# Fox, band and mixture-of-experts step: experts 0 and 1 picked from normed rows in chunk order, slot lists made on TensorE

### What does this kernel compute?

```python
def hier_moe(h, w_r1, b_r1, w_r2, b_r2, w_g, w_u, w_d):
    ...
    grp = jnp.argmax(l1, axis=-1)
    ...
    top_v, top_i = lax.top_k(jax.nn.softmax(l2g, axis=-1), TOP_K_INNER)
    top_v = top_v / jnp.sum(top_v, axis=-1, keepdims=True)
    eid = grp[:, None] * EXPERTS_PER_GROUP + top_i
    gate = jnp.sum(jax.nn.one_hot(eid, N_EXPERTS, dtype=jnp.float32)
                   * (wg[:, None] * top_v)[..., None], axis=1)
    y = jnp.zeros((B * S, Dm), jnp.float32)
    for e in range(N_EXPERTS):
        a = jax.nn.silu(x @ w_g[e]) * (x @ w_u[e])
        y = y + gate[:, e:e + 1] * (a @ w_d[e]).astype(jnp.float32)
    return y.astype(h.dtype).reshape(B, S, Dm)
```

### Which lines change?

- The rows after the last norm are written in chunk order (`norm_rows`), into three buffers of their own. The one-hot products for experts 0 and 1 take these rows as stationary operand and give the picked rows already transposed; the PSUM copy and the eight transposes are left out. The 24 products are 128 columns wide, where six of 512 columns were before; they start tile by tile.
- The first gate product needs the first half of the picked channels at its start and the second half from its fifth chunk on.
- The slot lists for the first round come from one-hot products on TensorE (`slot_lists`), which stand between the first gate and the first up product. The scatter to HBM and the load back run only if later rounds are needed.
- The rank count uses bfloat16 operands; the one-hot rows for the picking are made ahead of the copies of the ranks; the gate values are worked out later.
- Rank r of expert e goes to slot (17 r + 31 e) mod 64; before, it was a stride of 4 slots that was the same for every expert.
- The clearing of the gather buffers and two index constants move ahead of the last norm on GpSimd.

The diff, cut to its core (declarations of tiles and semaphores, the constants and the later rounds are left out):

```diff
...
+STRIDE, BACK, TURN = 17, 49, 31
+assert STRIDE * BACK % SLOTS == 1 and NTOK <= 512
...
         moh = route[:, 96:288].rearrange("p (k t e) -> p k t e", k=2, t=TILES)
-        mboth = route[:, 288:384].rearrange("p (t e) -> p t e", t=TILES)
+        mboth = route[:, 288:336].bitcast(BF16).rearrange("p (t e) -> p t e", t=TILES)
         posb = sb("posb", [P, TILES, NE])
-        reached = route[:, 384:504].rearrange("p (a g) -> p a g", a=2 * TILES)
-        in_16 = route[:, 504:510]
-        in_64 = route[:, 510:516]
-        kprod = route[:, 516:612].rearrange("p (t e) -> p t e", t=TILES)
-        sixteens = sb("sixteens", [P, ROUNDS * 4])
+        turned_rank = route[:, 624:630].bitcast(I32)
+        whole_rank = route[:, 630:636].bitcast(I32)
+        expert_turn = last_place[:, :, :].rearrange("p t e -> p (t e)")
+        kprod = route[:, 528:624].rearrange("p (t e) -> p t e", t=TILES)
+        key_of = route[:, 336:528].rearrange("p (k t e) -> p k t e", k=2, t=TILES)
+        in_slot = [[pT[:, a:a + SLOTS] for a in row] for row in ((1280, 1344, 1024), (1088, 0, 528))]
...
         in_place = pT[:, 640:640 + TILES * 2 * SLOTS].rearrange("p (t e s) -> p t e s", t=TILES, e=2)
-        last_place = sb("last_place", [P, TILES, 2])
...
             store(o["mem_v_p"][0, 0].rearrange("(b p) h d -> p b (h d)", p=P), mv, mk_stored)
+            pool.wait_ge(mk_stored, 32)
+            pool.memset(xg[:, :, :], 0.0)
+            pool.iota(slot_step, pattern=[[BACK, 2 * SLOTS]], base=0, channel_multiplier=0).then_inc(slot_step_ready, 1)
...
                 rsqrt(N_FFN + t)
+                if t == 0:
+                    step(pool.memset(idx_all[:, ROUNDS * NE:], 0))
+                    pool.iota(row_of.rearrange("p (r e) -> p r e", r=ROUNDS), pattern=[[2 * SLOTS * NE, ROUNDS], [2, NE]], base=0,
+                              channel_multiplier=2 * NE, allow_small_or_imprecise_dtypes=True).then_inc(row_of_ready, 1)
                 pool.wait_ge(hn_ready, N_FFN + t + 1)
-                store(hn_d[OFF[t]:OFF[t] + ROWS[t], :], hn[0:ROWS[t], (N_FFN + t) % 2, :], hn_stored[t])
+                store(hn_d[OFF[t]:OFF[t] + ROWS[t], :], rows_n[t][0:ROWS[t], :], hn_stored[t])
...
                 pool.wait_ge(hn_stored[t], 16)
-            pool.wait_ge(mk_stored, 32)
-            pool.memset(xg[:, :, :], 0.0)
-            step(pool.memset(idx_all[:, ROUNDS * NE:], 0))
-            pool.iota(row_of.rearrange("p (r e) -> p r e", r=ROUNDS), pattern=[[2 * SLOTS * NE, ROUNDS], [2, NE]], base=0,
-                      channel_multiplier=2 * NE, allow_small_or_imprecise_dtypes=True).then_inc(row_of_ready, 1)
-            pool.wait_ge(slot_ready, 1)
-            pool.wait_ge(slot_zeroed, 16)
-            for t in range(TILES):
-                for k in range(2):
-                    pool.indirect_dma_start(
-                        out=slot_d, out_offset=bass.IndirectOffsetOnAxis(ap=slot[0:ROWS[t], k, t:t + 1], axis=0),
-                        in_=tokid[0:ROWS[t], t:t + 1], in_offset=None).then_inc(slot_stored, 16)
-            pool.wait_ge(slot_stored, 16 * 2 * TILES)
-            for half in range(2):
-                pool.dma_start(idx_all[half * SLOTS:(half + 1) * SLOTS, 0:ROUNDS * NE].rearrange("p (r e) -> p r e", r=ROUNDS),
-                               slot_d.rearrange("(r p e) a -> p r (e a)", p=SLOTS, e=NE)).then_inc(idx_in, 16)
-            pool.wait_ge(idx_in, 32)
...
+            pool.wait_ge(idx_ready, 1)
...
             rows_out(NE - 4, 0)
+            pool.wait_ge(slot_ready, 1)
...
             with pool.If(most > SLOTS):
+                pool.wait_ge(slot_zeroed, 16)
+                for t in range(TILES):
+                    for k in range(2):
+                        pool.indirect_dma_start(
+                            out=slot_d, out_offset=bass.IndirectOffsetOnAxis(ap=slot[0:ROWS[t], k, t:t + 1], axis=0),
+                            in_=tokid[0:ROWS[t], t:t + 1], in_offset=None).then_inc(slot_stored, 16)
+                pool.wait_ge(slot_stored, 16 * 2 * TILES)
+                for half in range(2):
+                    pool.dma_start(idx_all[half * SLOTS:(half + 1) * SLOTS, NE:ROUNDS * NE].rearrange("p (r e) -> p r e", r=ROUNDS - 1),
+                                   slot_d.rearrange("(r p e) a -> p r (e a)", p=SLOTS, e=NE)[:, 1:, :]).then_inc(idx_in, 16)
+                pool.wait_ge(idx_in, 32)
+                pool.wait_ge(y_row_ready, 2)
...
+            def norm_rows(t):
...
+                square(N_FFN + t, xres[0:ROWS[t], t, :])
+                if t == 1:
+                    act.wait_ge(mk_stored, 32)
+                act.wait_ge(rstd_done, N_FFN + t + 1)
+                act.activation(rows_n[t][0:ROWS[t], :].rearrange("p (c q) -> p c q", c=C),
+                               xres[0:ROWS[t], t, :].rearrange("p (q c) -> p c q", c=C), ACT.Copy,
+                               scale=rstd[0:ROWS[t], 2 * (N_FFN + t):2 * (N_FFN + t) + 1]).then_inc(hn_ready, 1)
...
             for t in range(TILES):
-                if t == 2:
-                    act.wait_ge(hn_stored[0], 16)
...
                     a_out(act, "co", t, half)
-                norm(N_FFN + t, xres[0:ROWS[t], t, :])
+                norm_rows(t)
...
-            a_in(act, "route")
-            for t in range(TILES):
-                act.wait_ge(hn_stored[t], 16)
-            act.wait_ge(rows_picked, 1)
-            act.activation(picked[:, 0:512], pS[1][:, 0:512], ACT.Copy).then_inc(picked_copied, 1)
+            act.wait_ge(hn_stored[0], 16)
...
             bank = take_a("pos")
-            mm(bank[:, 0:NE], stri[:, :], mboth[:, 0, :], start=True, stop=True)
+            mm(bank[:, 0:NE], stri_b[:, :], mboth[:, 0, :], start=True, stop=True)
...
                 after = bank[:, NE * (t + 1):NE * (TILES + 1)].rearrange("p (a e) -> p a e", e=NE)
-                mm(after, ones[:, :], mboth[:, t, :].unsqueeze(1).to_broadcast([P, TILES - t, NE]), start=t == 0, stop=False)
+                mm(after, ones_b[:, :], mboth[:, t, :].unsqueeze(1).to_broadcast([P, TILES - t, NE]), start=t == 0, stop=False)
             for t in range(1, TILES):
-                mm(bank[0:ROWS[t], NE * t:NE * t + NE], stri[0:ROWS[t], 0:ROWS[t]], mboth[0:ROWS[t], t, :], start=False, stop=False)
-            mm(bank[:, NE * TILES:NE * (TILES + 1)], ones[0:ROWS[2], :], mboth[0:ROWS[2], 2, :], start=False, stop=True).then_inc(a_ready, 1)
+                mm(bank[0:ROWS[t], NE * t:NE * t + NE], stri_b[0:ROWS[t], 0:ROWS[t]], mboth[0:ROWS[t], t, :], start=False, stop=False)
+            mm(bank[:, NE * TILES:NE * (TILES + 1)], ones_b[0:ROWS[2], :], mboth[0:ROWS[2], 2, :], start=False, stop=True).then_inc(a_ready, 1)
...
-                pe.wait_ge(in_place_ready, 1)
-                for half in range(2):
-                    cs = slice(half * 512, half * 512 + 512)
+                for t in range(TILES):
+                    pe.wait_ge(in_place_ready, t + 1)
+                    pe.wait_ge(hn_ready, N_FFN + t + 1)
+                    src = rows_n[t][0:ROWS[t], :].rearrange("t (c p) -> t c p", c=C)
+                    which = in_place[0:ROWS[t], t, :, :].rearrange("p e s -> p (e s)")
+                    for half in range(2):
+                        for c in range(4):
+                            last = mm(pTr[half][:, c * P:(c + 1) * P], src[:, 4 * half + c, :], which, start=t == 0 and c == 0, stop=t == TILES - 1 and c == 3)
+                        if t == TILES - 1:
+                            last.then_inc(xt_ready, 1)
...
+            def slot_lists():
...
+                pe.wait_ge(in_slot_ready, 1)
+                for k in range(2):
                     for t in range(TILES):
-                        last = mm(pS[1][:, cs], in_place[0:ROWS[t], t, :, :].rearrange("p e s -> p (e s)"),
-                                  xres[0:ROWS[t], t, cs], start=t == 0, stop=t == TILES - 1)
-                    last.then_inc(rows_picked, 1)
-                pe.wait_ge(picked_copied, 2)
-                src = picked.rearrange("s (p c) -> s c p", c=C)
-                for half in range(2):
-                    for c in range(4):
-                        last = nc.tensor.transpose(pTr[half][:, c * P:(c + 1) * P], src[:, 4 * half + c, :], ident[:, :])
-                    last.then_inc(xt_ready, 1)
+                        for half in range(2):
+                            last = mm(pS[1][half * SLOTS:(half + 1) * SLOTS, 0:NE], in_slot[k][t][0:ROWS[t], :], key_of[0:ROWS[t], k, t, :],
+                                      start=k == 0 and t == 0, stop=k == 1 and t == TILES - 1)
+                last.then_inc(idx_turned, 1)
...
                 pe.nop().then_inc(pe_passed, 1)
-                src = xg[:, b, :].rearrange("s (p c) -> s c p", c=C)
+                src = xg[:, b, :].rearrange("s (c p) -> s c p", c=C)
...
                 if x == 0:
-                    pe.wait_ge(xe_ready, 2 if picked else n + 1)
+                    pe.wait_ge(xe_ready, n + 1)
...
```

(108 more changed lines are left out.)

### What did one profiled run look like?

One profiled execution on the slowest core, in us unless ns is written; L12 is line 12 of the kernel. 1 busy time (PEld: TensorE's weight loads), 2 busy tenths in 40 slices (PEclk: granted clock), 3 DMA queues, 4 the chain that ended last, 5 costly groups with the idle time before them and its releaser, 6 DMA issues.

```text
span 855.7 us, 12393 instructions
## 1 busy us (share of the span) xinstructions
PE 763.5 (89%) x5086; PEld 462.8 (54%) x5086; DVE 199.0 (23%) x500; ACT 119.2 (14%) x284; POOL 113.3 (13%) x204
## 2 busy tenths in 40 slices
PE   5999999999999999899999998894999888888884
PEld 3677665556745656365555554553565545545441
DVE  2002343236432254521111110110111111101107
ACT  3111221114212233000000000000000000000002
POOL 2110000100011001412112121111121211211030
PEclk9999999999999998799999999997999999999997
DMA  9965973240077425289999999999999999999982
GB/s 263 365 244 174 340 250 104 90 170 1 19 279 293 155 99 184 103 350 383 406 419 421 404 413 422 411 400 405 421 421 410 424 417 423 420 423 422 424 341 95
DMA packets 58856, 261.08 MB, mean 305 GB/s; under 512 B 13735, under 2 KB 30143, under 8 KB 46096
## 3 DMA queue, kind: packets, MB, share of 16 engines
q1 hardware_dynamic: 49904, 244.54, 72.7%
q0 software_dynamic: 7712, 15.68, 5.2%
q10 hardware_dynamic: 1184, 0.04, 0.1%
HBM read 248.32 MB, written 24.45 MB: 319 GB/s over the span
## 4 chain that ended last, share of the span: by engine, by line
PE 62%; DMA 29%; DVE 5%; issue 2%; ACT 0%; POOL 0%; SPq 0%; DVEq 0%; POOLq 0%; ACTq 0%
DMA ring<-in_w_exp_gate 16%; PE pA L1534 14%; PE pA L1094 12%; PE pS L1561 7%; PE pA L1100 7%; DMA ring<-in_w_exp_up 5%; DMA ahead<-in_w_exp_gate 4%; PE pA L1117 3%; PE pS L1548 2%; DMA ring<-y_d,slot 2%; PE pTr L1521 1%; DMA ring<-in_w_in 1%; PE pS L1506 1%; PE pS L1183 1%; PE pA L1127 1%
## 5 line engine op out<-in xcount | busy, mean ns | idle before, releaser
L1534 PE MATMUL pA<-ring,zone 128*64 128x256 f32 x1536 | 178.3, 385 | 28.4 <-DMA ring<-in_w_exp_up 12.9
L1534 PEld LDWEIGHTS pA<-ring,zone 128*64 128x64 f32 x1536 | 115.0, 138 | 91.9 <-issue 24.1
L1561 PE MATMUL pS<-ring,zone 128*64 128x512 f32 x384 | 87.7, 598 | 14.1 <-DVE zone L1998 13.3
L1094 PE MATMUL pA<-hT,ring 128*128 128x320 f32 x320 | 88.1, 434 | 1.6 <-DVE hT L1668 1.2
L1987 DVE TENSOR_TENSOR zone<-zone,pA 128x256 f32<-128x256 f32 x32 | 13.5, 421 | 271.2 <-ACT zone L1002 271.2
L1094 PEld LDWEIGHTS pA<-hT,ring 128*128 128x128 f32 x320 | 60.0, 190 | 26.0 <-DVE hT L1668 1.4
L1534 PE MATMUL pA<-ahead,zone 128*64 128x256 f32 x512 | 60.4, 390 | 9.8 <-DMA ahead<-in_w_exp_up 8.8
L1009 ACT ACTIVATE zone<-pS 128x512 f32<-128x512 f32 x32 | 19.1, 597 | 325.2 <-PE pS L1561 325.2
L1561 PEld LDWEIGHTS pS<-ring,zone 128*64 128x64 f32 x384 | 25.9, 136 | 58.0 <-issue 42.2
L1534 PEld LDWEIGHTS pA<-ahead,zone 128*64 128x64 f32 x512 | 37.6, 140 | 32.8 <-DMA ahead<-in_w_exp_up 14.2
L1998 DVE COPY zone<-pS 128x256 f32<-128x256 f32 x32 | 13.6, 424 | 137.0 <-PE pS L1548 137.0
(11 more groups left out here) (302 smaller groups left out, 727.2 us busy)
## 6 DMA issues: line engine op xcount, KB each, us to landing
ring<-in_w_exp_gate SPq DMA_DIRECT2D x24, 2048.0 KB, 34.4
ring<-in_w_exp_up SPq DMA_DIRECT2D x24, 2048.0 KB, 34.9
ring<-in_w_exp_down SPq DMA_DIRECT2D x24, 2048.0 KB, 33.9
ahead<-in_w_exp_gate SPq DMA_DIRECT2D x8, 2048.0 KB, 30.0
ahead<-in_w_exp_up SPq DMA_DIRECT2D x8, 2048.0 KB, 35.0
ahead<-in_w_exp_down SPq DMA_DIRECT2D x8, 2048.0 KB, 36.7
ring<-in_w_in SPq DMA_DIRECT2D x6, 2048.0 KB, 14.0
y_d<-zeros SPq DMA_DIRECT2D x1, 8192.0 KB, 43.3
```

Of the source, the lines that this page charges most:

```text
L1094: last = mm(bank[:, 0:n], w[:, c, m * P:(m + 1) * P], xT[:, c, 0:n], start=c == 0, stop=c == C - 1)
L1534: last = mm(pA[b][half * SLOTS:(half + 1) * SLOTS, x * HF:(x + 1) * HF], xeT[:, b, c, :], w[:, c, half * HF:(half + 1) * HF], start=c == 0 ...
L1561: last = mm(pS[b][half * SLOTS:(half + 1) * SLOTS, 0:512], aT[:, b, f, :], w[:, f, half * 512:(half + 1) * 512], start=f == 0, stop=f == F ...
```

### How long did it take before?

| what | value |
|---|---|
| median of the measured runs | 856.88 us |
| the profiled execution, its own time | 857.51 us |
| its span in the profile | 855.7 us |
| TensorE busy | 763.5 us (89%) |
| VectorE, ScalarE, GpSimd busy | 199.0, 119.2, 113.3 us |
| HBM read, written | 248.32 MB, 24.45 MB |
| chain that ended last | PE 62%, DMA 29%, DVE 5%, issue 2% |

### Faster or slower?

The kernel now needs 1.5% less time.

The kernel after takes 845.0 us (median of 4 runs, 844.0 to 845.93), the kernel before 857.67 us in the same comparison (855.93 to 859.97). The ratio is 0.9852, with a 95% interval of 0.9829 to 0.9876: 12.7 us or 1.5% faster. The profiled execution took 845.24 us, with a span of 843.2 us against 855.7.

What follows compares the result with a forecast made beforehand. The stream of expert weights, restarting when the first gate product is done, was taken as the bound; 1.85 - 0.3 + 2.65 made 4.2 us earlier, with up to 1 us from row spread: 852.3 us, range 848.0 to 856.0.

Steps and rivals of the forecast that it cites:

- the reason named first: Whole kernel: the stream of expert weights sets the end, so what counts is how much earlier the first gate product ends.
- a restart 4.2 us earlier: Chain up to the first gate product: it ends 4.2 us earlier, summed as 1.85 - 0.3 + 2.65.
- up to 1 us: Weight stream and last gather: a more even spread of rows over the DMA engines may give up to 1 us.
- I keep the 10.17 us, since the clock was at 0.50: Picking of rows for experts 0 and 1: same column work at the 1.2 GHz clock, so still 10.17 us.
- The step up to the start of the picking: Ahead of the picking: 0.95 us from starting after two one-hot operations, about 0.9 from moved VectorE operations and bfloat16 rank product.
- From the picking to the first gate product: Copy, transposes and gain took 2.95 us; with the first half's scaling beside the last picks, 2.65 us less.
- the 0.3 us left for the rest: Between the picking's end and the first gate product: 0.3 us remains of the former 2.95.
- The 0.3 us for more weight loads: Picking: 24 products of 128 columns instead of 6 of 512 cost 0.3 us more for weight loads.
- a mean rate of 410 to 422 GB/s: Weight stream: it already ran at 410 to 422 GB/s, so there is little to win.
- The way to the other side: Narrow products keep 1.2 GHz longer: picking 14 us, first gate product 7, 860 us with slot lists; slower had chance 0.07.
- 1.5 had been put down: Behind the first gate product: slot lists add about 1.5 us to TensorE, where it has slack.

### Why was the prediction wrong in size?

The kernel became faster, as forecast, and for the reason named first: what bounds it is the stream of expert weights, which restarts when the first gate product ends, so that what is taken off the chain ahead of that product shows in the time. The forecast was a restart 4.2 us earlier and up to 1 us more from the spread of the rows, 852.3 us in all. Measured were 845.0 us, with the restart 11.07 us earlier in the trace (365.69 to 354.62 us) and 2.48 us less from there to the last gate product, of which 1.05 us were given back behind it. (The restart is the first load of expert weights behind the full buffers; the picking is the one-hot products that fetch the rows of experts 0 and 1.) That the restart carries the time is shown by holding back the picking in the kernel after: the restart came 5.7 us later, counted from the last router product, and the kernel took 852.02 us instead of 845.0, 7.0 more. The 1.3 us beyond the restart are not explained; in the profiled execution 1.8 us lay ahead of the stage.

The main cause of the larger gain, in the traces of before and after, is the granted clock of TensorE during the picking, at 1.00 instead of 0.50: the picking took 4.46 us less, where no change had been put down. About 4.2 of them are the clock's, since the old wide products took 6.00 us in a trace where it was at 1.00 throughout. How much of that is in the medians is known only within bounds.

**The step that failed most: "I keep the 10.17 us, since the clock was at 0.50".** The picking took 5.71 us, 4.46 us less, with the granted clock at 1.00 (2.4 GHz) throughout, where it had been 0.50 (1.2 GHz) for about 8.6 of the 10.17 us. The number of columns was the same, as the prediction said; the clock was carried over from the old stretch to the new one, although the change also alters what TensorE does just ahead of it. In the kernel before, the clock was back at 1.00 at 343.8 us and fell again at 347.2, for 10.3 us. Around that time TensorE had 1.02 us of idle time, a rank product of 32 to 96 columns in float32, one filler product and 0.84 us of idle time ahead of the picking at 348.85. In the kernel after, there is 0.25 us of idle time ahead of the rank product, which is now in bfloat16, and none ahead of the picking, since the one-hot rows are made earlier, and the clock stayed at 1.00 from there on. With 3.83 us of idle time put back ahead of the same narrow products, the clock fell at 351.6 us, came back at 355.0, and they took 7.44 us. So in this trace idle time just ahead was enough to lose the clock; which part of the change kept it is not separated. The Trainium skill, page "TensorE: Matmul & The Clock Gate", section "HAM oscillation — how this bites in real kernels", describes a clock that falls again when TensorE waits between its bursts of work; the 7.44 us of the run with the gap agree.

How much of the gain is the clock's is known only within bounds. The same six wide products (512 columns each) took 10.17, 6.00, 6.70 and 9.26 us in the trace of before and in three traces of it with one small edit each. In the 6.00 us case the clock fell over the first gate product instead, 5.40 us for 3.72. Against 5.71 us for the 24 narrow ones (128 columns each) this makes 1.0 to 4.5 us. In the kernel after and in three variants of it without the gap ahead of the picking, it was 5.71 us each time. The shape of the products is not what lost the clock: wide ones ran in part or whole at 1.00, and narrow ones lost it behind a gap. More filler products on unused data in the kernel before (four ahead of the rank product and two behind it, for three and one) brought 6.70 us, and 856.12 us against 857.67; they left no idle time ahead of the picking, but 1.81 us ahead of the rank product, where it had been 1.02, so whether a filled stretch holds the clock stays open. So does why the clock stayed down for 10.3 us in one trace, 6.8 in another and 3.4 in three.

In the kernel before, a shorter picking hardly reached the time. In the three variants (the clearing of the buffers moved, more filler products, the rank product in bfloat16) the restart came 3.0 to 3.5 us earlier behind the router product than in the trace of before, but the last up product only 1.1 to 1.5 us earlier, and the medians were 0.8 to 1.6 us below those of before. In the kernel after, the last up product came 13.1 us earlier, counted in the same way.

**The step that was missing: GpSimd's clearing of the gather buffers.** The diff moves a memset of 1.79 us, which the prediction did not mention. In the kernel before it ran beside the two VectorE casts of the expert numbers, on the chain to the rank product. They took 1.39 us; after the move, 0.24. With the memset put back alone, they took 1.36 us and the stream restarted 1.11 us later; with it moved alone in the kernel before, they took 0.24. So 1.15 us of the 11.07 come from here. The Trainium skill, page "SBUF — State Buffer", section "SBUF: two separate sides", says that VectorE, in some of its forms, and GpSimd use one pair of ports, and that whoever holds it blocks the other for the whole instruction. By that rule a short cast waits for a long memset to end; the traces agree, since the casts ended at 343.91 us, just behind the memset at 343.87.

**The step up to the start of the picking: 1.85 us forecast, 2.44 measured.** The rank product took 1.65 us in float32 and 0.54 in bfloat16, and the picking starts when two of the six one-hot rows are made. This was right in kind and 0.6 us short.

**From the picking to the first gate product: 2.65 us less was forecast, 3.02 measured.** The copy from PSUM and the transposes are gone, and the scaling of the first half ran beside the last picks. The first gate product started as they ended, so that the 0.3 us left for the rest were not needed.

**The 0.3 us for more weight loads** did not show: the wide products took 6.00 us where the clock was at 1.00 throughout, in the kernel before with the clearing moved, and the 24 narrow ones, with their 24 sets of weights, took 5.71 at 1.00, 0.3 less.

**The spread of rows: "up to 1 us" was too low for what lies behind the restart.** Rows packed into slots 0 to 19 and on made the kernel 850.44 us, and the last up product came 464.93 us behind the restart instead of 460.42, with nothing else changed. With the map of before in the kernel after, the last gate product came 451.59 us behind the restart, against 450.21 to 450.90 in three traces with the new map, and the kernel took 848.54 us beside a kernel before of 858.4, a ratio of 0.9876 (0.9849 to 0.9903) against 0.9852 (0.9829 to 0.9876). So the map matters; what the step from the old to the new is worth is not resolved, 2.1 us by the ratios, whose intervals overlap, and 0.7 to 1.4 by the traces. The prediction had argued from a mean rate of 410 to 422 GB/s that little was to be won. The rate after is 420 GB/s between 700 and 750 us, much as before: the mean rate does not tell the maps apart.
**What stays open.** In four traces of the kernel before and its variants the last gate product came 452.7 to 454.8 us behind the restart, in the kernel after with the old slots 451.6. So 1.1 to 3.2 us are neither the slots nor the restart. In all four, TensorE also stood still twice ahead of gate or up products, 7.2 to 9.2 us in sum, with no releaser that the profile shows ("issue"), while the DMA share was 1.01. In the trace of before:

```profile
589.04 1.98 PE L1534 MATMUL pA<-ring,zone 128*64 128x256 f32 x8 [4.30 <-issue]
...
595.96 4.69 PE L1534 MATMUL pA<-ring,zone 128*64 128x256 f32 x24 [4.94 <-issue]
```

In the kernel after there was only one such wait, of 1.5 us, ahead of a down product. The weight load due behind these waits went out 235.0 us behind the restart, where in the kernel after with the picking held back the same load went out at 223.7; most of the 11.3 us were made up later, and 2.2 were left at the last gate load. Two loads earlier the two traces had been 0.5 us apart. So these waits may be a part of the open 1.1 to 3.2 us; this was not tried.

**The way to the other side** (narrow products that leave the clock at 1.2 GHz, a picking of 14 us, 860 us) did not come: 5.71 us at 1.00. The slot lists on TensorE took 1.20 us behind the first gate product, and 1.5 had been put down, rightly, as off the path: the restart is issued at 354.62 us, as they run.

### What carries over to other kernels?

Where the granted clock of a stretch is at its lower level, ask what TensorE did just ahead, and whether the change alters that. See from stretches of 1 us where in it the clock fell and came back; price the stretch at both levels and let the range hold both. Read a moved instruction of GpSimd against the VectorE instructions that it runs beside, before and after, even where its own engine is idle. And where gathers and scatters share the DMA engines with a stream that sets the end, a mean rate near its peak does not show that their rows are well spread; the time from the restart to the last load does.

### What did the runs show of the hardware?

A stride costs on the reading side. The last norm's scaling on ScalarE reads its rows with a stride of eight floats in the kernel after and takes 2.17 us for 128x1024, where reading in order took 1.14; it is off the path. The eight transposes of gathered rows, which now read in order, went the other way. Groups of the page by line, before (L1521) and after (L1541) (count, busy us, mean ns, idle before):

```profile
L1521 PE MATMUL pTr<-ident,zone 64*128 64x64 f32 x240 | 32.5, 276 | 0.0
```

```profile
L1541 PE MATMUL pTr<-ident,zone 64*128 64x64 f32 x240 | 21.0, 228 | 0.0
```

That is 11.5 us less of TensorE's time over the stream. TensorE waits for weights there, so little of it should show in the kernel's time; it was not tried alone.

A memset of 1.79 us on GpSimd can stretch a VectorE operation on three numbers per partition from 0.17 to 0.79 us, or a pair of casts from 0.24 to 1.39, while a tensor_tensor operation (0.43 us for two) and a reciprocal one (0.17 us) beside the same memset kept their times. Which operation is hit changed with the start of the memset: 0.44 us ahead of the casts in the trace of before, 0.35 us behind their start in the kernel before with the rank product in bfloat16, where they took 0.24 us and the other operation 0.79.
